# Decoder layer on eight cores: output projection's rows turned two tiles late and modulated in place, up starting with one token half, final adds reordered

**Profiler page.** The page is one execution under the profiler, slowest core; times in us unless marked ns, Lnnn a source line. Parts: engine busy times, 40 slices in busy tenths (PEclk is TensorE's granted clock), DMA queues, the critical chain, the costliest instruction groups (busy, mean ns, idle before and its releaser), DMA issues.

```text
span 4545.8 us, 61230 instructions; the slowest of 8 cores (4507.5 to 4545.8 us)
## 1 busy us (share of the span) xinstructions
PE 4235.7 (93%) x23034; PEld 2065.2 (45%) x23034; DVE 1738.3 (38%) x2990; ACT 1484.8 (33%) x2794; POOL 116.1 (3%) x209
## 2 busy tenths in 40 slices
PE   1799998999979999999968999999999799999998
PEld 1344445544434444444434444666544344444443
DVE  1324446543356665510114114334212555555103
ACT  2332334420254444400122103666401544444101
POOL 0000000000000000000000000000000000000000
PEclk9889999999999999999989999999999899999999
DMA  9747871266655564344682332011233633333346
GB/s 197 139 79 134 161 134 29 46 116 111 121 155 95 97 107 79 63 78 78 136 203 61 74 75 40 15 22 38 66 79 79 181 75 75 75 77 76 70 94 171
DMA packets 46435, 432.07 MB, mean 95 GB/s; under 512 B 5152, under 2 KB 5184, under 8 KB 19136
## 3 DMA queue, kind: packets, MB, share of 16 engines
q0 software_dynamic: 25488, 328.22, 40.6%
q1 hardware_dynamic: 20656, 99.93, 6.7%
HBM read 718.57 MB, written 37.77 MB: 166 GB/s over the span
## 4 chain that ended last, share of the span: by engine, by line
PE 85%; DMA 7%; DVE 4%; ACT 2%; issue 2%; DVEq 0%; POOL 0%; SPq 0%; ACTq 0%; POOLq 0%
PE ps L349 62%; PE ps L1074 12%; PE ps L886 3%; PE ps L872 3%; PE ps L873 2%; DMA wslot<-w_ada 2%; DVE sb_scr L370 1%; ACT sb_scr L356 1%; DMA sb_xtr<-out 1%; DMA sb_big<-h_scr 1%; DMA sb_scr<-wsT 1%; PE ps L844 1%; DMA sb_scr<-out 1%; DVE sb_mrg L365 1%; DMA out<-sb_scr 0%
## 5 line engine op out<-in xcount | busy, mean ns | idle before, releaser
L349 PE MATMUL ps<-sb_big,wslot 128*128 128x512 bf16 x5632 | 1235.2, 382 | 0.0
L349 PE MATMUL ps<-sb_mrg,wslot 128*128 128x512 bf16 x5632 | 1222.4, 380 | 2.3 <-ACT sb_mrg L356 2.3
L356 ACT ACTIVATE sb_scr<-ps 128x512 f32<-128x512 f32 (+4 forms) x1044 | 591.6, 573 | 1793.5 <-PE ps L349 1377.9
L349 PEld LDWEIGHTS ps<-sb_mrg,wslot 128*128 128x128 bf16 x5632 | 552.4, 98 | 669.8 <-issue 10.2
L349 PEld LDWEIGHTS ps<-sb_big,wslot 128*128 128x128 bf16 x5632 | 553.1, 98 | 665.6 <-issue 24.7
L370 DVE SCALAR_TENSOR_TENSOR sb_scr<-sb_scr,sb_cols 128x512 f32<-128x512 f32 x704 | 527.9, 751 | 504.1 <-ACT sb_scr L356 466.5
L1074 PE MATMUL ps<-wslot,sb_big 128*128 128x512 bf16 x2048 | 457.3, 380 | 0.0
L1074 PEld LDWEIGHTS ps<-wslot,sb_big 128*128 128x128 bf16 x2048 | 201.0, 98 | 243.1 <-issue 2.7
L356 ACT ACTIVATE ps<-ps 128x512 f32<-128x512 f32 x128 | 74.5, 582 | 695.7 <-DVE sb_mrg L360 281.1
L360 DVE TENSOR_TENSOR sb_mrg<-ps,sb_scr 128x512 bf16<-128x512 f32 (+1 forms) x96 | 66.4, 692 | 593.1 <-PE ps L349 317.6
L356 ACT ACTIVATE sb_scr<-ps,sb_cols 128x512 f32<-128x512 f32 x352 | 271.9, 773 | 17.1 <-DMA out<-sb_scr 16.6
(11 more groups left out here) (158 smaller groups left out, 3031.0 us busy)
## 6 DMA issues: line engine op xcount, KB each, us to landing
wslot<-w_up POOLq DMA_DIRECT2D x44, 2048.0 KB, 15.7
wslot<-w_ada POOLq DMA_DIRECT2D x24, 2048.0 KB, 28.4
wslot<-w_down POOLq DMA_DIRECT2D x28, 1408.0 KB, 11.7
sb_scr<-x SPq DMA_DIRECT2D x32, 1024.0 KB, 7.4
wslot<-w_uv POOLq DMA_DIRECT2D x16, 2048.0 KB, 17.8
wslot<-w_ag POOLq DMA_DIRECT2D x16, 2048.0 KB, 15.2
wslot<-w_bg POOLq DMA_DIRECT2D x16, 2048.0 KB, 15.3
wslot<-w_out POOLq DMA_DIRECT2D x8, 2048.0 KB, 14.5
```

The source lines that it names most:

```text
L349: ins = e.matmul(out, lhsT=a, rhs=b, start=(k == 0), stop=(k == len(pairs) - 1))
L356: P.op("act", lambda e: e.activation(out=out, in_=in_, func=func, **kw), reads=[in_] + extra + list(reads), writes=[out] + acc + list(writes))
```

**Old kernel.**

| | before |
|---|---|
| time, median of 3 runs | 4569.64 us (4554.12 to 5110.91) |
| profiled execution: own time / span of its slowest core | 4547.42 / 4545.8 us |
| TensorE busy / VectorE / ScalarE | 4235.7 / 1738.3 / 1484.8 us |
| granted TensorE clock, mean of the slowest core | 0.976 |
| ScalarE, 128x2048 f32 to bf16 (square) | 1.91 us |
| VectorE, scaling of 128x2048 f32 to bf16 | 1.29 us |
| 128x1024 bf16 eviction, ScalarE / VectorE | 1.02 / 0.69 us |
| modulation of 128x512 bf16 in place, VectorE / ScalarE (in the opening) | 415 / 800 ns |
| eight modulating 128x128 evictions, VectorE / ScalarE | 2.10 / 2.89 us |
| VectorE copy of two halo columns | 161 ns |

**Computes.**

```python
for _ in range(DEPTH):
    h = rmsnorm(x, pre_norm1_g) * (1.0 + scale1) + shift1
    z = h @ w_in
    u, v, q_lat, kv_lat, k_pe, g_a, g_b = jnp.split(z, IN_SPLITS, axis=-1)
    y_a = gmlp_spatial_gating(gelu(u), gelu(v), gm_ln_g, gm_ln_b, gm_w_s, gm_b_s) @ w_branch_a
    y_b = mla_attention(q_lat, kv_lat, k_pe, ...) @ w_branch_b
    merged = sigmoid(g_a) * y_a + sigmoid(g_b) * y_b
    x = x + gate1 * rmsnorm(merged @ w_out, post_norm1_g)

    h = rmsnorm(x, pre_norm2_g) * (1.0 + scale2) + shift2
    up = causal_dwconv(h @ w_up, conv_w, conv_b)      # width 3 along the sequence
    gate_h, val_h = jnp.split(up, 2, axis=-1)
    x = x + gate2 * rmsnorm((silu(gate_h) * val_h) @ w_down, post_norm2_g)
```

**Change tried.** In the output projection the scaling of the normalised row moves to ScalarE, rows are turned two tiles late with two wide 128x1024 evictions without modulation, and the modulation follows in place over 512 tokens, for the first half after tile 5, for the second after the last turn. The turns of the last two tiles are handed to up, which begins with token half 0 of weight blocks 0 and 1 and does those turns between cells. x has three buffers. Up's conv buffer holds one token half, so every cell copies its two halo columns in and out. Block 0's final adds do the second column half of all rows first, eight pieces in V and eight in U; the mask weights and bias are loaded and set up in V's third quarter (block 1), and two tiles later than before in block 0.

```diff
     def vphase(plan, blk):
...
-                    bg(4 if blk == 0 else 1)
-                    if n == 0 and j == (0 if blk == 0 else 3):
-                        if blk == 1:
-                            bg(99)
+                    if blk == 0:
+                        bg(4)
+                    elif j < 2 and n % 2 == 0:
+                        bg(1)
+                    if n == 1 and j == 2 * blk:
                         gmlp_load(plan)
-                    if n == 3 and j == (0 if blk == 0 else 3):
+                    if n == 5 and j == 2 * blk:
                         gmlp_setup(plan)
...
     def uphase(plan, blk):
...
-                    bg(3)
+                    if blk == 0:
+                        bg(3)
+                    elif j in (1, 2) and i % 2 == 0:
+                        bg(1)
...
     def wout_phase(plan, blk):
...
+        xs3 = [scr[:, 0:4096].bitcast(F32), xtr[:, 4096:8192].bitcast(F32), scr[:, 4096:8192].bitcast(F32)]
...
         def finish(n):
-            b, r0 = n % 2, T0 + n * 128
-            stt(xs[b], y1[:, n, :], row_rstd(64 + 4 * n, 4), xs[b], ALU.mult, ALU.add)
-            P.dma("sp", "st%d" % b, lambda e: e.dma_start(out=out_d[r0:r0 + 128, :], in_=xs[b]), reads=[xs[b]], writes=[("x1", r0)])
+            b, r0, xb = n % 2, T0 + n * 128, xs3[n % 3]
+            stt(xb, y1[:, n, :], row_rstd(64 + 4 * n, 4), xb, ALU.mult, ALU.add)
+            P.dma("sp", "st%d" % (n % 3), lambda e: e.dma_start(out=out_d[r0:r0 + 128, :], in_=xb), reads=[xb], writes=[("x1", r0)])
             sq = stat[:, 96 + n:97 + n]
-            act(xn[b], xs[b], AF.Square, accum_out=sq)
+            act(xn[b], xb, AF.Square, accum_out=sq)
             rstd(sq, sq, D)
-            ts(xn[b], xs[b], sq, None, ALU.mult)
-            if n + 2 < NTT:
-                load_x(n, r0 + 256, x_d)
+            act(xn[b], xb, AF.Copy, scale=sq)
+            if n + 3 < NTT:
+                load(n + 3)
+
+        def turn2(n, pb):
+            for half in range(2):
+                pv = ps[2 * pb + half][:, :].bitcast(BF16)
+                src = xn[n % 2][:, half * 1024:(half + 1) * 1024]
...
+                P.op("pe", tr, reads=[src, ident[:, :]], writes=[pv])
+                o = mrg[:, half * 8:half * 8 + 8, n * 128:(n + 1) * 128]
+                pk = pv.rearrange("p (k q) -> p k q", k=8)
+                if half == 0:
+                    act(o, pk, AF.Copy)
+                else:
+                    copy(o, pk)
+
+        def modulate(t, every):
+            for kc in range(KC):
+                o = mrg[:, kc, t * 512:(t + 1) * 512]
+                if kc % every == every - 1:
+                    act(o, o, AF.Identity, scale=gscale(1, kc), bias=gshift(1, kc))
+                else:
+                    ts(o, o, gscale(1, kc), gshift(1, kc), ALU.mult, ALU.add)
...
         for n in range(NTT):
             part(2, n)
             part(3, n)
+            if n >= 2:
+                turn2(n - 2, n % 2)
             finish(n)
-            if n >= 1:
-                turn(xn[(n - 1) % 2], (n - 1) % 2, 1, lambda kc: mrg[:, kc, (n - 1) * 128:n * 128])
-        turn(xn[(NTT - 1) % 2], (NTT - 1) % 2, 1, lambda kc: mrg[:, kc, (NTT - 1) * 128:NTT * 128])
+            if n == 5:
+                modulate(0, 99)
+
+        def last():
+            turn2(7, 0)
+            modulate(1, 3)
+        return [lambda: turn2(6, 0), last]

-    def ffn_up(plan, blk):
+    def ffn_up(plan, blk, rest):
...
-        banks(0, 8)
+        banks(2, 6)
...
+                hk = hb[gv][nc_[0] % 2]
                 mm(out, [(wv[:, kc, c0:c0 + 128], h[:, kc, :]) for kc in range(KC)], [wv, h])
-                if t == 0 and blk == 1:
-                    copy(hb[gv][:, 0:2], halo[:, ch, :])
-                new = hb[gv][:, 2 + t * 512:514 + t * 512]
-                act(new, out, AF.Copy)
+                copy(hk[:, 0:2], halo[:, ch, :])
+                act(hk[:, 2:514], out, AF.Copy)
...
-                if t == 1 and blk == 0:
-                    copy(halo[:, ch, :], hb[gv][:, 1024:1026])
+                copy(halo[:, ch, :], hk[:, 512:514])
...
+        wp.live = 2
+        w01 = [wp.next(("up", blk, j)) for j in range(2)]
+        for t in range(2):
+            for j in range(2):
+                for f2 in range(2):
+                    cell(w01[j], j, f2, t)
+                    if rest:
+                        rest.pop(0)()
+        banks(0, 8)
+        if blk == 0:
+            ada_bg(plan, 20)
-        for j in range(nj):
+        for j in range(2, nj):
...
     def x1_at(blk, k):
-        r0 = blk * NT + k // 2 * 128
-        nb = len(x1p[blk])
-        return x1p[blk][k % nb], k % nb, out_d[r0:r0 + 128, k % 2 * 1024:(k % 2 + 1) * 1024], ("x1", r0)
+        if blk == 0:
+            n, h, b = k % 8, 1 - k // 8, (k % 3 if k < 8 else (0, 3, 4)[k % 3])
+        else:
+            n, h, b = k // 2, k % 2, k % 3
+        r0 = blk * NT + n * 128
+        return n, h, x1p[blk][b], b, out_d[r0:r0 + 128, h * 1024:(h + 1) * 1024], ("x1", r0)
```

More of the change, by code:

```diff
@@ L309, in build @@
     y1 = big[:, :].bitcast(F32).rearrange("p (n o) -> p n o", n=8)
-    hb = [scr[:, 2080 * i:2080 * i + 2052].bitcast(F32) for i in range(2)]
+    hb = [[scr[:, 1028 * (2 * i + k):1028 * (2 * i + k + 1)].bitcast(F32) for k in range(2)] for i in range(2)]
     yb = [scr[:, 4160 + 1024 * i:5184 + 1024 * i].bitcast(F32) for i in range(2)]
@@ L315, in build @@
     y2c = xtr[:, 0:8192].bitcast(F32).rearrange("p (n o) -> p n o", n=8)
-    x1p = ([xtr[:, 8192:10240].bitcast(F32), scr[:, 10240:12288].bitcast(F32), scr[:, 8192:10240].bitcast(F32)],
+    x1p = ([xtr[:, 8192:10240].bitcast(F32), scr[:, 10240:12288].bitcast(F32), scr[:, 8192:10240].bitcast(F32),
+            xtr[:, 0:2048].bitcast(F32), xtr[:, 2048:4096].bitcast(F32)],
            [kvgT[:, 0, :].bitcast(F32), kvgT[:, 1, :].bitcast(F32), kpe_dup[:, :].bitcast(F32)])
@@ L985, in part, with load @@
             sumsq(out, 64 + 4 * n + j)
+        xs3 = [scr[:, 0:4096].bitcast(F32), xtr[:, 4096:8192].bitcast(F32), scr[:, 4096:8192].bitcast(F32)]
+        def load(n):
+            xb = xs3[n % 3]
+            P.dma("sp", "xw%d" % (n % 3), lambda e: e.dma_start(out=xb, in_=x_d[T0 + n * 128:T0 + (n + 1) * 128, :]), writes=[xb])
         def finish(n):
-            b, r0 = n % 2, T0 + n * 128
-            stt(xs[b], y1[:, n, :], row_rstd(64 + 4 * n, 4), xs[b], ALU.mult, ALU.add)
-            P.dma("sp", "st%d" % b, lambda e: e.dma_start(out=out_d[r0:r0 + 128, :], in_=xs[b]), reads=[xs[b]], writes=[("x1", r0)])
+            b, r0, xb = n % 2, T0 + n * 128, xs3[n % 3]
+            stt(xb, y1[:, n, :], row_rstd(64 + 4 * n, 4), xb, ALU.mult, ALU.add)
+            P.dma("sp", "st%d" % (n % 3), lambda e: e.dma_start(out=out_d[r0:r0 + 128, :], in_=xb), reads=[xb], writes=[("x1", r0)])
@@ L991, in finish, with tr @@
             sq = stat[:, 96 + n:97 + n]
-            act(xn[b], xs[b], AF.Square, accum_out=sq)
+            act(xn[b], xb, AF.Square, accum_out=sq)
             rstd(sq, sq, D)
-            ts(xn[b], xs[b], sq, None, ALU.mult)
-            if n + 2 < NTT:
-                load_x(n, r0 + 256, x_d)
-        load_x(0, T0, x_d)
-        load_x(1, T0 + 128, x_d)
+            act(xn[b], xb, AF.Copy, scale=sq)
[5 more added lines that the diff above has]
+                src = xn[n % 2][:, half * 1024:(half + 1) * 1024]
+                def tr(e, pv=pv, src=src):
+                    for k in range(8):
+                        ins = e.transpose(out=pv[:, k * 128:(k + 1) * 128], in_=src[:, k * 128:(k + 1) * 128], identity=ident[:, :])
+                    return ins
+                P.op("pe", tr, reads=[src, ident[:, :]], writes=[pv])
[5 more added lines that the diff above has]
+                    copy(o, pk)
@@ L1000, in wout_phase @@
+        def modulate(t, every):
[5 more added lines that the diff above has]
+                    ts(o, o, gscale(1, kc), gshift(1, kc), ALU.mult, ALU.add)
+        for n in range(3):
+            load(n)
         wp.live = 1
@@ L1024, in ffn_up @@
             return
-        banks(0, 8)
-        if blk == 0:
-            for i in range(2):
-                P.op("dve", lambda e, i=i: e.memset(hb[i][:, 0:2], 0.0), writes=[hb[i][:, 0:2]])
+        banks(2, 6)
+        nc_ = [0]
         def cell(wv, j, f2, t):
@@ L1032, in cell @@
             h = mrg[:, :, t * 512:(t + 1) * 512]
+            nc_[0] += 1
             for gv in range(2):
                 out, ch, c0 = gbank(), f + FC * gv, f2 * 256 + gv * 128
+                hk = hb[gv][nc_[0] % 2]
                 mm(out, [(wv[:, kc, c0:c0 + 128], h[:, kc, :]) for kc in range(KC)], [wv, h])
-                if t == 0 and blk == 1:
-                    copy(hb[gv][:, 0:2], halo[:, ch, :])
-                new = hb[gv][:, 2 + t * 512:514 + t * 512]
-                act(new, out, AF.Copy)
+                copy(hk[:, 0:2], halo[:, ch, :])
+                act(hk[:, 2:514], out, AF.Copy)
```

(30 more changed lines are left out.)

**Predicted.** TensorE was taken to bound the kernel, so only its idle time counts. Gains of 40 us (projection), 38 us (block 1's start) and block 0's 4.9 us wait sum to 83 us from about 4558: 4475 us, range 4440 to 4520.

**Effect.** New time over old: 1.0067, so slower.

The changed kernel took 4597.59 us (median of 7 runs), the one before 4562.05 us: slower by 0.67% (ratio 1.0067, 95% interval 1.0046 to 1.0087). In a second measurement the ratio was 1.015 (1.013 to 1.017). The forecast was 4475 us and faster. In some runs one die or both ran at a lower clock and the kernel took longer: ratios and ranges leave these out, and the trace of the kernel with the halo alone (experiment 2) is read on cores of the die that kept its clock.

A forecast was written before the change was run, and what follows sets the result against it.

The forecast's parts named there:

- 85 us of VectorE, which has idle time there: Up stage, both blocks: 528 added halo copies of 0.16 us, 85 us on VectorE, not counted in the forecast time.
- The way to slower that the forecast named: Block 0's up pays all copies, ScalarE's queue gives back the projection's 40 us: 4600 us; chance of slower 0.03.
- Start of block 1: Block 1's start: mask weights and bias load issued earlier, waits of 11 and 6 us against 50; gain 38 us.
- Projection: Output projection's second half, both blocks: 10.2 us a row tile against 11.58, up starting earlier; net 20 us a block.
- the loss at up's start: Start of up: of about 29 us won, some 9 us a block lost again to waits for the last rows.
- Block 0's set-up: Block 0's mask set-up, done later: saves its 4.9 us wait.

The follow-up runs named there:

- experiment 2: The kernel before with only up's conv buffer changed: one token half, halo columns copied in every cell; 4638.65 us against 4517 to 4521 us.

**Why the prediction was wrong.**

Forecast: 4475 us, 83 us faster, in three gains: 40 us in the projection, 38 us at the start of block 1, 5 us in block 0's set-up. Measured: 0.7% slower in one measurement, 1.5% in another.

**Main cause: halo copies that ScalarE waits for.** The change makes up's conv buffer hold one token half, so every cell copies two halo columns in and out on VectorE. The halo columns share a 64-byte unit of the program's dependency tracker with the columns that ScalarE evicts into, so each eviction waits for a 0.16 us copy that stands behind VectorE's earlier work. ScalarE and VectorE become one serial loop: 7.2 us a cell, 10.4 us where VectorE also does modulation sums, against TensorE's 6.9. Moving the halo columns into a unit of their own (padded buffers), with the same instructions in the same order, took the kernel from 4584 to 4587 us down to 4467 to 4470 us, from 1.5% slower than before to 1.06% faster. The per-cell halo alone, put into the kernel before, made the projection's end and up 86 and 30 us longer in the two blocks.

**The step that failed** was "85 us of VectorE, which has idle time there": the added copies were put at nothing in the sum. The amount was right: 528 copies of 0.16 us, and VectorE is only some 60% busy in that stage (119.9 of 200 us). What was wrong was to price an added operation by its duration on an engine with idle time, and not to ask who waits for it: the wait cost about 116 us. The way to slower that the forecast named was up in block 0, as VectorE's copies being paid in full; block 1, with no modulation sums, lost time as well, and the trace before already showed such an eviction waiting for a halo copy, in the one token half of block 1 that had one (86 times, 175.7 us). That way's sum, 4600 us, came close to the 4598 us measured by luck: it took 85 us for the copies and the projection's whole gain as given back, where the waits cost 116 us and some 13 us of the projection's gain stayed. The Trainium skill, Perfetto Trace Analysis, section Optimizing Scalar/DVE Operations, speaks of such a case: ScalarE and VectorE that are not saturated but cause bubbles on other engines. The trace agrees that this was one: 173 us of TensorE busy in a 200 us stretch of block 0's up, which was 200 of 200 before, with VectorE at 60%. Its remedy there, shorter instructions, was not tried.

**Start of block 1: right.** Forecast were 11 us of wait for the mask weights, 6 us before the first mix, and a gain of 38 us; measured 12.3 us, 6.3 us and 34.7 us. With the reordering alone the kernel was 0.8% faster (0.9919, 0.9891 to 0.9948).

**Projection: the loop was right, the end was not.** Forecast were 10.2 us a row tile; measured 9.99 us. Up was to start about 29 us earlier and lose 9 us of that again, a net gain of 20 us a block. The start came out: with the padded buffers TensorE was ready for up's first cell 61.8 us after the last product before the projection's first finished row (block 0), in place of 91.4 us with the old projection. But projection and up together were only about 3 and 10 us shorter than with the old projection, and the kernel about 12 us faster in all (4470 us against 4482). So the term that was mis-sized is the loss at up's start: about 26 us in block 0 and about 20 us in block 1, not 9.

Two waits make most of it. Up's first cell waits 12.5 us (13.4 us in block 1) for a PSUM bank that is emptied behind the last rows, as the forecast said. The other wait it did not name: up's conv buffers lie where a finished row is still being stored, so ScalarE and VectorE wait 6 to 8 us for that store, and the turn of the last tile, behind them, waits 4 to 7 us. The store took 20.7 us, where the stores of that stretch took 5.1 us in the median, and it is on the chain that ended last. Giving the first cell other PSUM banks cut its wait to 3.8 us and brought others of 4.3 and 6.9 us, with the time within about 5 us of what it was: the store takes as long (18.8 us). No run keeps the conv buffers off that row, so what this would give back is not measured.

**Block 0's set-up: nearly right.** The 4.9 us wait is gone, and U's start came 3.3 us earlier with the adds reordered alone than in the kernel with the halo alone, which has the old opening (one core each). The 27 us seen between the first pair of traces are mostly TensorE's clock (last section).

**What to carry to other kernels.**

An added operation costs what waits for it, not what it lasts: before pricing a small copy by its duration on an idle engine, follow both of its neighbours in the recorded order and see whether it closes a loop between two engines. Where waits are derived from memory ranges in coarse units, keep parts that different engines write in units of their own; 14 columns of padding were worth 116 us here. Work deferred past a stage's end still stands in the in-order queues of the engines that do it, and a buffer that is being stored is not free until the store has landed, so the next stage's first evictions wait for both.

**What the runs showed of the hardware that was not expected.**

TensorE's granted clock in block 0's V (165 to 300 us) was 0.80 on six cores of the kernel before and 0.96 on the two others; core 1 and core 2, of one die (windows; span, busy us of TensorE, its weight loads, VectorE, ScalarE and GpSimd, granted clock, DMA share and GB/s):

```profile
165.00:300.00 135.00, 129.29 (x546) 58.03 (x545) 35.93 (x73) 48.51 (x127) 3.37 (x7) 0.80 0.62 104
...
165.00:300.00 135.00, 128.01 (x658) 62.27 (x667) 47.60 (x90) 56.17 (x140) 3.17 (x6) 0.96 0.68 108
```

The 0.80 lies between the engine's two levels, 1.2 and 2.4 GHz: sixteen products take 4.20 us there, until about 326 us, and 3.45 us elsewhere, and such a core comes some 30 us later to the end (4536 to 4546 us against 4508 and 4512 us). The old opening does not force it: the kernel with the halo alone has that opening, and six of its cores had 0.95 to 0.97 in V. Five traces with the new opening do not show it on any core (0.95 to 0.99); whether the new opening prevents it, no run tells. It can explain why the kernel before is about 40 us longer in the first measurement: in its runs of 4514 to 4522 us all cores had a mean granted clock of 0.981 to 0.985, as cores 2 and 3 here (0.984), where the six others had 0.976 or 0.977.

Two more traces have a clock of 0.79 to 0.81 from V on, but there it lasts, to 1000 us and beyond: on cores 0 and 1 in the second trace of the changed kernel, on cores 4 and 5 in that of the kernel with the halo alone, while the other two cores of the same die had 0.98 to 1.00 from 300 to 1000 us. The Trainium skill, TensorE: Matmul & The Clock Gate, Part 1, describes a peak-current limiter that takes a whole die to 13/16 of the clock. The size fits (0.81); that cores 2 and 3 kept 0.96 beside cores 0 and 1 at 0.80 does not. What lowers the clock stays open.

The store that up's first evictions waited for took 20 us in the changed kernel too, in a stretch where the DMA engines were 72% busy. VectorE's first halo copy there:

```profile
1290.73 0.17 DVE L375 COPY sb_scr<-sb_halo 128x2 f32<-128x2 f32 x1 [7.61 <-DMA out<-sb_scr]
```
